# Reordering the state-space stage of a two-layer kernel, with VectorE's skewed products still fed by ScalarE

## The edit

Nothing of what is computed changes; where and when it is done does.

- TensorE: `norm_0` moves from behind ada(4) to behind ada(8), waits for twelve rt copies, and multiplies the unscaled `XN0` by a diagonal block of scales (`DIAG`) in place of a transpose of scaled rows. r_rounds use four banks (6, 7, 2, 3) in place of two. The column matmuls of sections 0 and 1 come earlier among their neighbours, strips(1) ahead of state_inputs(1), adas are spread otherwise, and lag_products(2) and (3) go ahead of (0) and (1). Two output banks change (`y_bank`), and lag_products(2) waits for all strip copies and no longer for section 4.
- ScalarE: scales two 128x128 blocks and not the input; r_turned(1) goes behind wide(0), wide(1) ahead of r_turned(3), four rt copies behind o_turned(0), o_turned(1) behind the UT copies; R8T and the first lag of O are written early; the Sin passes go behind o_turned(3) and wide(2), with a table load ahead of their wait; wide(4) goes into the gated unit.
- VectorE: mod_rows(1) and the columns of section 1 go ahead of o_base(2), o_base and o_high alternate, phase_table goes behind o_high(1) and has a buffer of its own, mod_rows(2) goes behind the scans, mod_rows(4) into the gated unit; split_to(1) and both turn_outputs go ahead of the first z_lo.
- r_turned and r_high keep their form for all four blocks.

```diff
         U = at("s5_u", [P, NG, NJ], 156)
+        TURNY = at("s5_table_turns", [P, GI, NJ], 80)
+        DIAG = at("s5_row_scales", [P, TT, P], 188)
...
+        def rt_bank(i):
+            return (6, 7, 2, 3)[i % 4] if i < 12 else 6 + i % 2
+
         def y_bank(q):
-            return (0, 4, 2, 5)[q]
+            return (0, 6, 2, 7)[q]
...
                     pe.wait_ge(rblk_ok, r // 2 + 1)
-                    if i >= 2:
-                        pe.wait_ge(rt_ok, i - 1)
+                    if i >= 4:
+                        pe.wait_ge(rt_ok, i - 3 if i < 14 else i - 1)
                     for q in range(4):
-                        last = tr(PS[:, 6 + c, q * P:(q + 1) * P],
+                        last = tr(PS[:, rt_bank(i), q * P:(q + 1) * P],
...
                 pe.wait_ge(ct_ok, 2)
+                pe.wait_ge(rt_ok, 12)
...
                     for tt in range(TT):
-                        last = tr(PS[:, dt // 2, (dt % 2) * SEQ + tt * P:(dt % 2) * SEQ + (tt + 1) * P],
-                                  XN0[:, tt, dt * P:(dt + 1) * P], IDENT[:, :])
+                        last = mm(PS[:, dt // 2, (dt % 2) * SEQ + tt * P:(dt % 2) * SEQ + (tt + 1) * P],
+                                  XN0[:, tt, dt * P:(dt + 1) * P], DIAG[:, tt, :], start=True, stop=True)
...
                 if j == 2:
-                    pe.wait_ge(wide_ok, 5)
-                    pe.wait_ge(mod_ok, 2)
+                    pe.wait_ge(strip_ok, 8)
...
-            for n in range(5):
+            for n in range(6):
                 ada(n)
-            norm_0()
-            ada(5)
...
             r_round(3)
+            mod_columns(0)
...
             r_round(5)
-            mod_columns(0)
             ada(8)
+            norm_0()
...
             ada(10)
+            mod_columns(1)
             ada(11)
-            mod_columns(1)
+            ada(12)
             shuffle_inputs()
-            ada(12)
             strips(0)
+            ada(13)
...
             state_inputs(0)
+            ada(14)
+            strips(1)
             state_inputs(1)
-            strips(1)
-            for n in range(13, 16):
-                ada(n)
+            ada(15)
+            ada(16)
             strips(2)
-            ada(16)
+            ada(17)
             strips(3)
+            ada(18)
+            lag_products(2)
+            lag_products(3)
             lag_products(0)
-            ada(17)
             lag_products(1)
-            ada(18)
...
             ada(19)
-            lag_products(2)
-            lag_products(3)
...
                 g = n // 2 * 4
-                af(RTC[n % 2][:, g:g + 4, :].rearrange("p g s -> p (g s)"), PS[:, 6 + n % 2, :], cp)\
+                af(RTC[n % 2][:, g:g + 4, :].rearrange("p g s -> p (g s)"), PS[:, rt_bank(n), :], cp)\
...
                                   scale=NEGI[:, 1 - c, gi, 3:4])
-                if j == 0:
-                    af(O[:, 0, :, 0, :], CT[:, 0, :, :], cp)
-                    last = af(O[:, 1, :, 0, :], CT[:, 1, :, :], cp, scale=-1.0)
...
                 act.wait_ge(ct_ps, c + 1)
-                af(CT[:, c, :, :], PS[:, c, :].rearrange("p (h g) -> p g h", h=GH), cp).then_inc(ct_ok, 1)
+                ct = PS[:, c, :].rearrange("p (h g) -> p g h", h=GH)
+                af(CT[:, c, :, :], ct, cp)
+                if c:
+                    act.wait_ge(bb_ok, 1)
+                    act.wait_ge(const_ok, CONST["skip"])
+                af(O[:, c, :, 0, :], ct, cp, scale=(1.0, -1.0)[c]).then_inc(ct_ok, 1)
+                if c == 0:
+                    af(R8T[:, :, 1:], R8C[:, :].unsqueeze(2).broadcast_to([P, GI, NJ - 1]), cp)
+                    af(R8T[:, :, 0], IDENT[:, 0:GI], cp, scale=0.0).then_inc(tab_ok, 1)
             r_turned(0)
-            r_turned(1)
...
             for tt in range(TT):
-                af(XN0[:, tt, :], XN0[:, tt, :], cp, scale=ST[:, 8 + tt:9 + tt]).then_inc(n_tok, 1)
+                af(DIAG[:, tt, :], IDENT[:, :], cp, scale=ST[:, 8 + tt:9 + tt]).then_inc(n_tok, 1)
             wide(0)
+            r_turned(1)
...
                 rt_copy(n)
+            wide(1)
             r_turned(3)
-            wide(1)
-            for n in range(4, 12):
+            for n in range(4, 8):
...
             o_turned(0)
-            for n in range(12, 16):
+            for n in range(8, 16):
                 rt_copy(n)
-            o_turned(1)
...
                    ACT.Identity, bias=MOD[:, 0, dt:dt + 1], scale=MOD[:, 1, dt:dt + 1]).then_inc(n_f32, 1)
-            act.wait_ge(ang_ok, 3)
-            for c in range(2):
-                last = af(TAB[:, c, :, :].rearrange("p g j -> p (g j)"), TAB[:, c, :, :].rearrange("p g j -> p (g j)"),
-                          ACT.Sin, scale=2 * math.pi, **(dict(bias=HALFPI[:, :]) if c else {}))
-            last.then_inc(tab_ok, 1)
+            o_turned(1)
...
             strip_copies(1)
-            af(R8T[:, :, 1:], R8C[:, :].unsqueeze(2).broadcast_to([P, GI, NJ - 1]), cp)
-            af(R8T[:, :, 0], IDENT[:, 0:GI], cp, scale=0.0).then_inc(tab_ok, 1)
...
             wide(2)
+            af(ST[:, 20:21], EPSC[:, :], ACT.Sin)
+            act.wait_ge(ang_ok, 3)
+            for c in range(2):
+                last = af(TAB[:, c, :, :].rearrange("p g j -> p (g j)"), TAB[:, c, :, :].rearrange("p g j -> p (g j)"),
+                          ACT.Sin, scale=2 * math.pi, **(dict(bias=HALFPI[:, :]) if c else {}))
+            last.then_inc(tab_ok, 1)
...
             split_to(1)
-            wide(4)
...
                     af(SG[:, n % 2, tt, :], PS[:, n % 2 + 2 * tt, FB:], ACT.Sigmoid).then_inc(sig_ok, 1)
+                if n == 0:
+                    wide(4)
...
                 dve.wait_ge(o_low, 4 + j)
+                if j == 1:
+                    dve.wait_ge(rblk_ok, 4)
...
-                y, k, r = R8T[:, :, :], TAB[:, 1, :, :], TAB[:, 0, :, :]
+                dve.wait_ge(rt_ps, 12)
+                y, k, r = TURNY[:, :, :], TAB[:, 1, :, :], TAB[:, 0, :, :]
...
             r_high(3)
+            mod_rows(1)
             o_base(1)
-            mod_rows(1)
+            mod_columns(1)
+            o_base(2)
+            o_high(0)
+            o_base(3)
+            o_high(1)
...
             phase_table()
-            mod_columns(1)
-            o_high(0)
-            o_high(1)
-            o_base(2)
-            o_base(3)
...
             o_high(3)
-            mod_rows(2)
...
             scan(1)
+            split_to(1)
             turn_outputs(0)
+            turn_outputs(1)
...
             z_lo(1)
-            split_to(1)
-            turn_outputs(1)
...
             z_lo(3)
+            split_to(3)
+            mod_rows(2)
             mod_rows(3)
-            mod_rows(4)
...
                 split_to(min(8 + 2 * n, V_FFN + 4))
+                if n == 1:
+                    mod_rows(4)
...
             split_to(V_FFN + 4)
```

## What the kernel has to compute

```python
mod = c_act @ w_ada[i] + b_ada[i]                     # six sections: sh1, sc1, g1, sh2, sc2, g2
h = modulate(rms_norm(x, norm_g[i, 0]), sh1, sc1)
...
def s5_mixer(u, ...):
    dt = exp(log_dt); ab = exp(a * dt)                # complex, 64 groups x 64 states
    bb = (ab - 1) / a * b                             # complex input map, 16 inputs a group
    h[t] = ab * h[t-1] + bb @ u[t]                    # a scan over 256 tokens
    y = real(c @ h) + d * u
    z = gelu(y)
    gl = z @ w_glu
    return gl[..., :D] * sigmoid(gl[..., D:])
```

## The kernel as it stood

| what | value |
|---|---|
| time, median of three runs | 1034.6 us |
| the profiled execution's own time | 1034.53 us |
| its span, first to last instruction | 1032.7 us |
| TensorE busy, whole span | 975.3 us (94%) |
| VectorE busy | 826.1 us (80%) |
| ScalarE busy | 652.4 us (63%) |
| DMA, mean | 286 GB/s |

### One profiled run, no edit

The page is one execution under the profiler, slowest core; times in us unless marked ns, Lnnn a source line. Parts: engine busy times, 40 slices in busy tenths (PEclk is TensorE's granted clock), DMA queues, the critical chain, the costliest instruction groups (busy, mean ns, idle before and its releaser), DMA issues.

```text
span 1032.7 us, 17590 instructions
## 1 busy us (share of the span) xinstructions
PE 975.3 (94%) x6834; PEld 815.6 (79%) x6835; DVE 826.1 (80%) x1052; ACT 652.4 (63%) x859; POOL 37.2 (4%) x87
## 2 busy tenths in 40 slices
PE   6678899899999999989999999999999999999995
PEld 5446678899999979767978888888888888888884
DVE  7694775498778866996688998989899898998984
ACT  4884274544443445675577868778686786868762
POOL 2000000010000001001000000000000000000000
PEclk9887999999999999999899999999999999999998
DMA  9855584699979749512489999999999999999961
GB/s 305 351 204 168 164 300 133 242 338 354 318 272 319 272 186 367 205 41 64 137 301 383 332 398 315 383 367 319 401 320 380 377 325 391 320 392 343 364 229 63
DMA packets 130213, 295.34 MB, mean 286 GB/s; under 512 B 6357, under 2 KB 37322, under 8 KB 129882
## 3 DMA queue, kind: packets, MB, share of 16 engines
q1 hardware_dynamic: 125514, 282.26, 75.6%
q0 software_dynamic: 2864, 6.97, 1.9%
q10 hardware_dynamic: 1760, 5.06, 1.5%
HBM read 291.06 MB, written 3.16 MB: 285 GB/s over the span
## 4 chain that ended last, share of the span: by engine, by line
PE 86%; DVE 6%; ACT 5%; issue 1%; DMA 1%; ACTq 0%; SPq 0%; DVEq 0%
PE ps L637 25%; PE ps L639 24%; PE ps L638 24%; PE ps L804 2%; ACT s_rblk_turned L1427 1%; PE ps L1199 1%; PE ps L686 1%; PE ps L1041 1%; PE ps L767 1%; PE ps L726 1%; PE ps L1172 1%; PE ps L1173 1%; PE ps L1150 1%; PE ps L733 1%; DMA mod_rows<-ada_wide 0%
## 5 line engine op out<-in xcount | busy, mean ns | idle before, releaser
L2387 DVE TENSOR_TENSOR w_lo<-raw,w_hi 128x2048 fp32r<-128x2048 f32 x162 | 365.5, 2286 | 33.5 <-ACT w_hi L1676 33.5
L1676 ACT ACTIVATE w_hi<-raw 128x2048 fp32r<-128x2048 f32 x162 | 303.1, 1914 | 0.0
L637 PE MATMUL ps<-w_hi,xe_hi 128*128 128x512 f32 x448 | 177.7, 397 | 1.3 <-DVE xe_lo L2347 1.3
L639 PE MATMUL ps<-w_hi,xe_lo 128*128 128x512 f32 x448 | 175.3, 391 | 0.0
L638 PE MATMUL ps<-w_lo,xe_hi 128*128 128x512 f32 x448 | 174.7, 390 | 0.0
L1775 DVE TENSOR_TENSOR w_lo<-raw,w_hi 128x2048 fp32r<-128x2048 f32 (+3 forms) x59 | 131.4, 2247 | 26.1 <-ACT w_hi L1324 26.1
L1324 ACT ACTIVATE w_hi<-raw 128x2048 fp32r<-128x2048 f32 (+3 forms) x59 | 108.6, 1873 | 10.4 <-DMA raw<-in_mla_w_in 6.0
L637 PE MATMUL ps<-act_hi,w_hi 128*128 128x256 f32 x352 | 100.6, 286 | 1.9 <-DVE act_lo L1946 1.9
L639 PE MATMUL ps<-act_hi,w_lo 128*128 128x256 f32 x352 | 99.6, 283 | 0.0
L638 PE MATMUL ps<-act_lo,w_hi 128*128 128x256 f32 x352 | 99.6, 283 | 0.0
L637 PEld LDWEIGHTS ps<-w_hi,xe_hi 128*128 128x128 f32 x448 | 84.2, 188 | 18.3 <-issue 1.4
(11 more groups left out here) (442 smaller groups left out, 1597.2 us busy)
## 6 DMA issues: line engine op xcount, KB each, us to landing
raw<-in_moe_w_in SPq DMA_DIRECT2D x112, 1024.0 KB, 6.9
raw<-in_moe_w_out SPq DMA_DIRECT2D x56, 1024.0 KB, 8.0
raw<-in_w_ada SPq DMA_DIRECT2D x48, 1024.0 KB, 7.0
raw<-in_ffn_w_in SPq DMA_DIRECT2D x44, 512.0 KB, 6.4
raw<-in_ffn_w_out SPq DMA_DIRECT2D x11, 1024.0 KB, 7.6
raw<-in_ssm_w_glu SPq DMA_DIRECT2D x16, 512.0 KB, 5.9
raw<-in_mla_w_o SPq DMA_DIRECT2D x4, 1024.0 KB, 7.8
raw<-in_mla_w_uq SPq DMA_DIRECT2D x3, 768.0 KB, 7.2
```

The lines of the kernel that those rows point to most:

```text
L637: mm(dst, st[0], mv[0], start=first, stop=False)
L639: return mm(dst, st[1], mv[0], start=False, stop=last)
L1676: af(HI[:, (V_MOE + m) % RING, :], RAW[:, (RAW_OF_W[V_MOE] + m) % RING, :], cp).then_inc(hi_done, 1)
L2387: tt_(LO[:, slot, :], RAW[:, (RAW_OF_W[V_MOE] + m) % RING, :], HI[:, slot, :].bitcast(F32), ALU.subtract)\
```

## A guess before measuring

The prediction took the gated unit's start at 129.44 us, set by the state-space stage before it, as the bound. Starting 12.5 earlier, less 1.5 given back, gave 11: 1034.5 - 11 = 1023.5 us, range 1019 to 1031.

## On the chip

New time over old: 0.9906, so faster.

The changed kernel took 1025.53 us (median of four runs, 1025.15 to 1027.66) beside 1035.2 for the kernel before (four runs, 1034.5 to 1037.84): a ratio of 0.9906, interval 0.9883 to 0.9929. It is 0.9% faster, inside the range and inside the forecast's own band; 2.0 us more than the 1023.5 named. The profiled execution of the first measurement took 1025.79.

A forecast was written before the change was run, and what follows sets the result against it.

The forecast's parts named there:

- the forecast's own band: Whole kernel: the central case, 1020.5 to 1027 us, chance 0.55.
- the old 0.66: Gated unit in the kernel before: 0.66 us lost to the second unit's low part; about 0.2 forecast for the new start.
- Up to section 1's columns: ScalarE's chain to the twelfth rt copy (51.4), norm_0 5.3, then 5.0: columns at 61.4 to 61.7, 2 us earlier.
- the tail: TensorE behind norm_0: two adas, two r_rounds with waits and the column matmuls, 5.0 us in all.
- A wait of about 12 us: VectorE waits some 12 us for section 1's columns, replacing its 7.07 us wait for section 0's columns.
- TensorE from shuffle_inputs: Shuffle, four strips, state inputs, adas 13 to 18 and short waits: 27.8 us, from 65.3 to 93.1.
- rival (a): Clock falls again over strip, ada and lag_products (4.6), gated unit's first group (up to 2.7): 1027 to 1031, chance 0.22.
- Behind it: Lag_products to last state_products 21.3 us plus 2.6 of gaps; then some 2.0 ahead of the gated unit.
- (b): More won: norm_0 at 3.84 (1.5), shuffle at full speed (1.7), smaller gaps (1.9): 1018.5 to 1020.5, chance 0.09.
- (c): Section 1's columns come no earlier, at about 66, with slow norm_0, adas and rounds: 1032.5 to 1034.5, chance 0.08.
- (d): TensorE stays at the lower clock from shuffle to gated unit, 29 us more: about 1052, chance 0.06.
- the three signs of being wrong: TensorE awaiting a scan before state_products; clock under 1.00 between 70 and 120; longer from gated unit's start to its end.

The follow-up runs named there:

- the second profile: The changed kernel itself measured and profiled once more, nothing altered: 1028.47 us against 1036.1, ratio 0.9921.
- the strips' order: The changed kernel with strips(1) and its ada moved from between the two state_inputs to behind them: 1036.82 us, ratio 1.0004.
- the kernel of ScalarE's row: The changed kernel with the last input block's high part made by VectorE alone, r_turned(3) dropped and o_turned(0) behind copies 8 to 11: 1017.96 us, ratio 0.9833.
- the transposes: The changed kernel with norm_0's products by a scaled diagonal made transposes of rows that ScalarE scaled beforehand: 1032.72 us, ratio 0.9983.
- the six products: The changed kernel with six extra 128x128 identity products in strips(1), their result read by nobody: 1027.40 us, ratio 0.9905.
- both edits: The changed kernel with VectorE alone making the last input block's high part, plus z_lo and the second unit's weight conversion earlier: 1015.45 us, ratio 0.9790.

## Afterwards

### Why the prediction was right, and where it was not

The mechanism held: ScalarE's row sets the stage's start, VectorE's new wait takes the old one's place, and no scan stands in front of TensorE. That the time came within 2.0 us of 1023.5 is in part luck, as two errors cancel. Ahead of the first state_inputs 2.5 us more were won than the sum has, behind it 6.0 were lost, and the gated unit started at 122.43 where the sum gives 119.0. Of the 11 us forecast 7.7 had arrived there, with the old 0.66; the two profiled executions differ by 8.7, and the last 1 us is not from the sum.

**Up to section 1's columns: the mechanism right, the sum 2 us too high.** Twelfth copy 51.4 forecast, 50.6 measured; norm_0 5.3 forecast, 3.81 measured; the tail 5.0 forecast, 5.2 measured. So the columns came at 59.7 where the sum is 61.7 (its "61.4 to 61.7 with hand-overs" leaves no room for any). norm_0's time depends on the clock: of seven profiles alike up to there two have 3.81, and five, the second profile of this kernel among them, 5.16 to 5.44, near the forecast. The copies were costed back to back at 6.5, which the four banks make true; nothing was said of that, and without it u_t comes 8 us later.

**VectorE: right.** A wait of about 12 us forecast, 10.40 measured; scan(0) from 88.6, measured 88.41; its end 99.0, measured 98.77.

**TensorE from shuffle_inputs: the step that failed.** 27.8 was forecast, 32.9 measured (63.67 to 96.59). Up to the first state_inputs the kernel was 2.5 us ahead (70.20 for 72.7 by the same sum); from there to the lag_products 20.4 was forecast and 26.4 measured. Two terms were too small. The kernel with z_lo earlier shows this stretch at full clock, in its chain of waits:

```profile
71.50 1.17 PE ps L773 x34
72.66 0.50 issue
...
77.65 0.91 issue
...
83.03 0.91 issue
...
94.32 4.07 PE ps L809 x116
```

It took 22.8, with 2.3 of gaps in which nothing was awaited; the sum priced such gaps only behind the lag_products. The low clock, which the sum put at nothing here and left to rival (a), adds the other 3.6.

**Behind it: right.** From lag_products to the last state_products 23.9 forecast with its gaps, 23.7 measured. Then 2.0 forecast ahead of the gated unit, 2.10 measured; 0.2 of the second unit's stall, none measured.

**The rivals.** (a) came true in part, in another place than it was put: over state_inputs(1) and two adas, not over the strips and lag_products, so its price of 4.6 is near to the 4.7 that these took longer, but 2.5 us had been won in front. Its second half, 2.7 for a first group of the gated unit at half speed, did not happen in the first profile and did in the second (8.33 for 5.57); that measurement, 1028.47, lies in (a)'s band. (b) came true in its first term (norm_0 3.81) and half of its second (shuffle_inputs 3.24 for 4.08), which is most of what was won in front. (c) and (d) did not happen, though the strips' order, low for some 20 us and with a wait on top, comes to the point where nothing is won.

Of the three signs of being wrong, "a clock under 1.00 between 70 and 120" came true. TensorE waited for no scan. From the gated unit's start to the later norm, taken as its end, it was 52.3 us for 53.3 before, but 55.1 in the second profile. Of the signs of being right, lag_products(2) came at 96.59 for 93 and the gated unit at 122.43 for 119.

The Trainium skill (TensorE: Matmul & The Clock Gate, section HAM oscillation) tells of waits between bursts of matmuls, behind which the clock is low again. At the gated unit's start the profiles lean that way: a low clock behind seven of nine waits of 2.1 us, and in none of the five profiles with a shorter one or none. But at 80 us the clock fell without a wait: TensorE had waited for no engine since 63.67, and had worked through the small products of shuffle, strips and state inputs and two adas, with issue gaps of 0.51 and 0.62. Gaps alone don't decide, as the kernel of ScalarE's row had one of 1.44 us at 70 and stayed at full clock. What does decide stays open.

### To carry to other kernels

Look for the engine whose queue sets the start of a stage, and take work out of that queue ahead of the piece that is awaited; the order of the lag products, beside it, was worth nothing. Price the buffers that make two engines' alternating steps independent as a part of the change, together with what has to move to free them. Before a stage is moved on one engine, see what stands behind it in the other engines' queues: strips(1) had ScalarE's copies, o_turned(3) and wide(2) behind it. And in a stage of small products, price TensorE's part by both clock levels.

### What was not expected

- The same program meets the low clock in different places: norm_0 took 3.81 and 5.33 us in two profiles, and the gated unit's first products ran at full speed in one and at half speed in the other. Of ten runs of one order of the strips the fastest and the slowest are 12.9 us apart.
- In the profile with this stretch at full clock the gaps in which nothing is awaited are longer: 0.50, 0.91 and 0.91 us where 0.51, 0.62 and 0.26 stood in a slower one. So a part of what the clock gave was lost there; whether the clock is the reason is not shown.
- 16 transposes of 128x128 in float32 take 1.94 us where 16 products of the same blocks are 32 instructions and take 3.81; and the kernel with the cheaper form was the slower.
- The next bound is in ScalarE's queue again. In four profiles (ScalarE's row, the transposes, the six products, both edits) strips(3) waits 0.22 to 0.49 us for the strip copies that stand behind o_turned(3), wide(2) and the Sin passes.
